# The sample's step, state and column of y computed among the gate units, and a new order at the start of the tail

### Which function is being tuned?

```python
def _mixer_output(x, o_attn, g, y_ssd, z, ssd_norm_w, w_out):
    lead = x.shape[:-1]
    a = o_attn.reshape(lead + (D_ATTN,)).astype(jnp.float32) * jax.nn.silu(g.astype(jnp.float32))
    s = _rmsnorm(y_ssd.reshape(lead + (D_SSD,)).astype(jnp.float32)
                 * jax.nn.silu(z.astype(jnp.float32)), ssd_norm_w)
    mixed = jnp.concatenate([a, s], axis=-1).astype(x.dtype)
    return x + mixed @ w_out
...
    dt = jax.nn.softplus(dt_raw.astype(jnp.float32) + dt_bias.astype(jnp.float32))
    a = -jnp.exp(a_log.astype(jnp.float32)).reshape(N_GROUPS, HEADS_PER_GROUP)
...
        h = h * jnp.exp(dtt * a)[..., None, None] + jnp.einsum(
            'bgrp,bgn->bgrpn', xt.astype(jnp.float32) * dtt[..., None], bt)
        return h, jnp.einsum('bgrpn,bgn->bgrp', h, ct)
...
    y = y + d_skip.astype(jnp.float32).reshape(N_GROUPS, HEADS_PER_GROUP)[..., None] * xs.astype(jnp.float32)
```

### What was edited?

The sample's step, state and column of y move from the start of the tail into the slots of the gate units (`LAST_KV + 4` to `LAST_KV + 12`; the gate units are `LAST_KV + 1` to `+ 8`). They use space in `K_raw` and the bank `k_turn`, their loads are issued behind the last key-value unit, and the column is kept in `y_col` over the barrier. The tail starts with y times z. The squares are added on VectorE over the channel tiles before TensorE sums over partitions (3 matmuls in place of 24, which the trace records as 48). The loads of `st`, `skip_col` and `xs` leave the tail, and `w_out`'s first slab is loaded ahead of o. GpSimd does one power ahead of the wait for the means. The turns of o and their products with g go between output units 1 and 4; the output units use two banks in place of three.

```diff
+                if u == LAST_KV + 1:
+                    sp.wait_ge(mm_done, LAST_KV + 1)
+                    sp.dma_start(small[:, 0:1], scr["dtT"][:, C_S:C_S + 1], allow_slow_non_contiguous=True).then_inc(e_in, 16)
+                    for j, name in enumerate(("dt_bias", "a_log")):
+                        sp.dma_start(small[:, 1 + j:2 + j], io[name].rearrange("(h o) -> h o", o=1)).then_inc(e_in, 16)
+                    sp.dma_start(head_rows, io["head_rows"]).then_inc(e_in, 16)
+                    sp.dma_start(st, io["state_s"]).then_inc(e_state_in, 16)
+                if u == LAST_KV + 12:
+                    sp.wait_ge(e_vector_step, 6)
+                    sp.dma_start(io["ssm_s"], st).then_inc(one_state_stored, 16)
...
+                if u == LAST_KV + 5:
+                    act.wait_ge(e_in, 64)
+                    act.activation(small[:, 3:4], small[:, 2:3], ACTF.Exp).then_inc(e_scalar_step, 1)
+                    act.wait_ge(e_vector_step, 1)
+                    act.activation(small[:, 5:6], small[:, 5:6], ACTF.Exp, scale=-1.0).then_inc(e_scalar_step, 1)
+                if u == LAST_KV + 7:
+                    act.wait_ge(e_vector_step, 3)
+                    act.activation(small[:, 7:8], small[:, 6:7], ACTF.Ln).then_inc(e_scalar_step, 1)
+                if u == LAST_KV + 9:
+                    act.wait_ge(e_vector_step, 5)
+                    act.activation(factors[:, 1:2], small[:, 9:10], ACTF.Exp).then_inc(e_scalar_step, 1)
...
+                if u == LAST_KV + 6:
+                    pe.wait_ge(e_vector_step, 2)
+                    turn_bank_free(*last_use)
+                    for g in range(2):
+                        last = pe.matmul(row_b[:, g, :], one_wide[:, g, :], ident[:, :], start=True, stop=True)
+                    last.then_inc(e_array_step, 1)
+                if u == LAST_KV + 9:
+                    pe.wait_ge(e_vector_step, 5)
+                    pe.wait_ge(e_scalar_step, 4)
+                    for m in range(KT):
+                        last = pe.matmul(spread_f[:, m, :], head_rows[:, m, :], factors, start=True, stop=True)
+                    last.then_inc(e_array_step, 1)
+                if u == LAST_KV + 11:
+                    pe.wait_ge(e_vector_step, 6)
+                    for g in range(2):
+                        last = pe.matmul(row_c[:, g, :], one_wide[:, 2 + g, :], ident[:, :], start=True, stop=True)
+                    last.then_inc(e_array_step, 1)
...
+            def step_of_one():
+                dve.wait_ge(e_scalar_step, 3)
+                order(dve.tensor_tensor(small[:, 7:8], small[:, 7:8], small[:, 5:6], ALU.mult))
...
+                order(dve.scalar_tensor_tensor(out=factors[:, 0:1], in0=small[:, 4:5], scalar=0.0, in1=small[:, 7:8], op0=ALU.max, op1=ALU.add))
+                dve.wait_ge(e_scalar_step, 1)
+                dve.sem_inc(e_vector_step, 1)
+                dve.scalar_tensor_tensor(out=small[:, 9:10], in0=small[:, 3:4], scalar=-1.0, in1=factors[:, 0:1], op0=ALU.mult, op1=ALU.mult).then_inc(e_vector_step, 1)
...
+            def state_of_one():
+                dve.wait_ge(e_array_step, 2)
+                order(dve.tensor_copy(per_ch, spread_f))
+                order(dve.tensor_tensor(xdt, xs_sb[:, 0:KT], per_ch[:, :, 0:1].rearrange("p m o -> p (m o)"), ALU.mult))
+                dve.wait_ge(e_state_in, 16)
+                order(dve.tensor_tensor(st, st, spread(per_ch[:, :, 1:2].rearrange("p m o -> p (m o)"), NST), ALU.mult))
+                for g in range(2):
+                    order(dve.tensor_tensor(outer[:, half_of(g), :], spread(xdt[:, half_of(g)], NST), repeat(row_b[:, g, :], KT // 2), ALU.mult))
+                dve.tensor_tensor(st, st, outer, ALU.add).then_inc(e_vector_step, 1)
+            def column_of_one():
+                dve.wait_ge(e_vector_step, 6)
+                dve.wait_ge(e_array_step, 3)
+                for g in range(2):
+                    order(dve.tensor_tensor(outer[:, half_of(g), :], st[:, half_of(g), :], repeat(row_c[:, g, :], KT // 2), ALU.mult))
+                order(dve.tensor_reduce(y_col[:, :], outer, axis=AX.X, op=ALU.add))
+                order(dve.tensor_tensor(skipped_x, xs_sb[:, 0:KT], skip[:, :], ALU.mult))
+                order(dve.tensor_tensor(y_col[:, :], skipped_x, y_col[:, :], ALU.add))
...
+                if u == LAST_KV + 4:
+                    dve.wait_ge(e_in, 64)
+                    dve.wait_ge(x_kept, 2 * X_TILES)
+                    order(dve.tensor_tensor(small[:, 4:5], small[:, 0:1], small[:, 1:2], ALU.add))
+                    dve.scalar_tensor_tensor(out=small[:, 5:6], in0=small[:, 4:5], scalar=-1.0, in1=small[:, 4:5], op0=ALU.mult, op1=ALU.max).then_inc(e_vector_step, 1)
+                    dve.tensor_copy(one_wide, spread(xs_sb[:, KT:], P)).then_inc(e_vector_step, 1)
+                if u == LAST_KV + 6:
+                    dve.wait_ge(e_scalar_step, 2)
+                    dve.tensor_scalar(small[:, 6:7], small[:, 5:6], 1.0, None, ALU.add).then_inc(e_vector_step, 1)
+                if u == LAST_KV + 8:
+                    step_of_one()
+                if u == LAST_KV + 10:
+                    state_of_one()
+                if u == LAST_KV + 12:
+                    column_of_one()
...
-        out_banks = [ctx.enter_context(nc.psum_tensor(f"e_out{b}", [P, 512], F32)) for b in range(3)]
+        out_banks = [ctx.enter_context(nc.psum_tensor(f"e_out{b}", [P, 512], F32)) for b in range(2)]
+        bank_t = ctx.enter_context(nc.psum_tensor("e_bank_t", [P, 512], F32))
         row_q = [ctx.enter_context(nc.psum_tensor(f"e_row_q{b}", [P, 512], F32)) for b in range(2)]
-        bank_bc = ctx.enter_context(nc.psum_tensor("e_bank_bc", [P, 512], F32))
+        bank_o = ctx.enter_context(nc.psum_tensor("e_bank_o", [P, 512], F32))
...
-            sp.dma_start(ident[:, :], io["ident"]).then_inc(ident_in, 16)
-            sp.dma_start(st[:, :, :], io["state_s"]).then_inc(state_in, 16)
             sp.dma_start(zT[:, :, :], tiles(scr["zT"])).then_inc(z_in, 16)
             sp.dma_start(y_own[:, :, 0:OWN], tiles(scr["ysT"])).then_inc(y_in, 16)
-            sp.dma_start(skip_col[:, :], io["skip_col"]).then_inc(const_in, 16)
-            sp.dma_start(ssd_col[:, :], io["ssd_col"]).then_inc(const_in, 16)
+            load_w(0)
             sp.dma_start(o_tok[:, :, :], scr["o"]).then_inc(o_in, 16)
             sp.dma_start(gT[:, :, :], tiles(scr["gT"])).then_inc(g_in, 16)
-            load_w(0)
             load_w(1)
...
-            act.wait_ge(step_in, 48)
-            act.activation(small[:, 3:4], small[:, 2:3], ACTF.Exp).then_inc(rate_exp, 1)
-            act.wait_ge(abs_ready, 1)
-            act.activation(small[:, 5:6], small[:, 5:6], ACTF.Exp, scale=-1.0).then_inc(abs_exp, 1)
...
-            act.wait_ge(log_ready, 1)
-            act.activation(small[:, 7:8], small[:, 6:7], ACTF.Ln).then_inc(logged, 1)
+            act.wait_ge(u_ready, 1)
+            act.activation(square[:, :, :], zT[:, :, :], ACTF.Square).then_inc(squared, 1)
...
-            act.wait_ge(decay_ready, 1)
-            act.activation(factors[:, 1:2], small[:, 9:10], ACTF.Exp).then_inc(factors_ready, 1)
...
-            act.wait_ge(near_made, 1)
-            act.copy(biased[:, :], bank_n[0:H, 0:NP * P + 1]).then_inc(near_out, 1)
-            act.wait_ge(u_ready, 1)
-            act.activation(square[:, :, :], zT[:, :, :], ACTF.Square).then_inc(squared, 1)
             high_w(0)
-            act.wait_ge(a_ready, 4)
-            act.wait_ge(ones_set, 4)
-            act.copy(mix_hi[:, 0:KT, 0:OWN], mix[:, 0:KT, 0:OWN]).then_inc(high, 1)
             for part in range(2):
                 act.wait_ge(s_ready, (part + 1) * KT // 2)
                 some = slice(KT + part * KT // 2, KT + (part + 1) * KT // 2)
                 act.copy(mix_hi[:, some, :], mix[:, some, :]).then_inc(high, 1)
             high_w(1)
+            act.wait_ge(near_made, 1)
+            act.copy(biased[:, :], bank_n[0:H, 0:NP * P + 1]).then_inc(near_out, 1)
             high_w(2)
+            act.wait_ge(a_ready, 4)
+            act.wait_ge(ones_set, 4)
+            act.copy(mix_hi[:, 0:KT, 0:OWN], mix[:, 0:KT, 0:OWN]).then_inc(high, 1)
             high_w(3)
...
-            dve.wait_ge(step_in, 48)
-            own(dve.tensor_tensor(small[:, 4:5], small[:, 0:1], small[:, 1:2], ALU.add))
...
-            dve.wait_ge(factors_spread, 1)
-            own(dve.tensor_copy(per_ch[:, :, :], spread_f))
-            own(dve.tensor_tensor(xdt[:, :], xs[:, 0:KT], per_ch[:, :, 0:1].rearrange("p m o -> p (m o)"), ALU.mult))
-            dve.wait_ge(state_in, 16)
-            own(dve.tensor_tensor(st[:, :, :], st[:, :, :], spread(per_ch[:, :, 1:2].rearrange("p m o -> p (m o)"), NST), ALU.mult))
-            dve.wait_ge(bc_made, 1)
...
-            for g in range(G):
-                own(dve.tensor_tensor(outer[:, group(g), :], spread(xdt[:, group(g)], NST), repeat(row_bc[:, 0, g, :], KT // G), ALU.mult))
```

(178 more changed lines are left out.)

31 lines of the change are left out of this document (9 added, 22 removed).

### What did one profiled run look like?

How to read it: one execution, slowest core, us unless ns; L and a number is a source line. 1 busy time by engine, 2 the same in 40 slices (tenths; PEclk the granted TensorE clock), 3 DMA queues, 4 the chain that set the end, 5 groups by cost and what they waited for, 6 DMA issues and landing times. The chain is left out here.

```text
span 1070.5 us, 18129 instructions; the slowest of 8 cores (1045.9 to 1070.5 us)
## 1 busy us (share of the span) xinstructions
PE 948.6 (89%) x7063; PEld 906.9 (85%) x7063; DVE 563.8 (53%) x1218; ACT 382.1 (36%) x641; POOL 178.4 (17%) x194
## 2 busy tenths in 40 slices
PE   3797889899998999798999999899999998864887
PEld 0576889899998999798999999899999997854867
DVE  3795656657635766544444544453444445315663
ACT  4742523234312433332343433333333346413311
POOL 0171000000000000233233142222222221000100
PEclk9998889999998999898999999998999999855799
DMA  6901132312131312204132230303030404119821
GB/s 165 249 1 56 54 90 63 111 56 72 40 117 52 79 54 80 96 21 145 57 123 61 74 105 6 113 20 111 6 119 6 119 7 148 55 33 262 270 94 65
DMA packets 64580, 92.48 MB, mean 86 GB/s; under 512 B 10735, under 2 KB 57759, under 8 KB 61024
## 3 DMA queue, kind: packets, MB, share of 16 engines
q1 hardware_dynamic: 59528, 90.63, 28.8%
q10 hardware_dynamic: 4968, 0.70, 0.4%
HBM read 80.39 MB, written 19.85 MB: 94 GB/s over the span
## 5 line engine op out<-in xcount | busy, mean ns | idle before, releaser
L974 PE MATMUL bank<-p_w_hi,p_K_hi 128*128 128x256 f32 (+1 forms) x704 | 206.2, 293 | 0.0
L974 PE MATMUL bank<-p_w_hi,p_K_lo 128*128 128x256 f32 (+1 forms) x704 | 200.7, 285 | 0.0
L974 PE MATMUL bank<-p_w_lo,p_K_hi 128*128 128x256 f32 (+1 forms) x704 | 200.4, 285 | 0.0
L974 PE MATMUL bank<-p_K_hi,p_w_hi 128*128 128x258 f32 (+5 forms) x592 | 187.8, 317 | 13.4 <-DVE p_K_lo L1219 7.2
L974 PE MATMUL bank<-p_K_hi,p_w_lo 128*128 128x258 f32 (+5 forms) x592 | 183.8, 310 | 0.0
L974 PE MATMUL bank<-p_K_lo,p_w_hi 128*128 128x258 f32 (+5 forms) x592 | 183.6, 310 | 0.0
L974 PEld LDWEIGHTS bank<-p_w_hi,p_K_hi 128*128 128x128 f32 (+1 forms) x704 | 132.8, 189 | 0.5
L974 PEld LDWEIGHTS bank<-p_w_lo,p_K_hi 128*128 128x128 f32 (+1 forms) x704 | 132.8, 189 | 0.0
L974 PEld LDWEIGHTS bank<-p_w_hi,p_K_lo 128*128 128x128 f32 (+1 forms) x704 | 132.7, 188 | 0.0
L974 PEld LDWEIGHTS bank<-p_K_hi,p_w_hi 128*128 128x128 f32 (+1 forms) x592 | 112.8, 190 | 18.6 <-issue 16.4
L974 PEld LDWEIGHTS bank<-p_K_hi,p_w_lo 128*128 128x128 f32 (+1 forms) x592 | 112.6, 190 | 2.8 <-issue 1.6
(11 more groups left out here) (295 smaller groups left out, 1800.9 us busy)
## 6 DMA issues: line engine op xcount, KB each, us to landing
p_w_raw<-w_slabs SPq DMA_DIRECT2D x26, 1024.0 KB, 5.8
p_table<-bias SPq DMA_DIRECT2D x16, 545.5 KB, 4.6
e_w_lo_raw<-w_outT SPq DMA_DIRECT2D x8, 1024.0 KB, 8.8
p_K_lo_raw<-xT SPq DMA_DIRECT2D x3, 1536.0 KB, 22.3
bias<-rows SPq DMA_DIRECT2D x8, 384.0 KB
p_F_lo_raw<-xT SPq DMA_DIRECT2D x2, 1408.0 KB, 20.4
bias<-rows SPq DMA_DIRECT2D x8, 321.0 KB
p_table<-bias SPq DMA_DIRECT2D x16, 160.0 KB, 5.1
```

The source lines that it names most:

```text
L974: last = pe.matmul(out, left, right, start=k == 0 and i == 0, stop=k == KT - 1 and i == 2)
```

### How long did it take before?

| what | us |
|---|---|
| median of 3 runs (1075.16 to 1127.6) | 1076.43 |
| the profiled execution's own time | 1072.24 |
| its span (slowest core, core 5) | 1070.5 |
| last normalised o in `project` / first DMA issue of `tail` | 954.6 / 959.6 |
| VectorE, state and column of y in the tail (from `per_ch` to y's column) | 976.2 to 983.6 |
| first matmul of output unit 0 | 1004.4 |
| exponential of the sample's scores | 1023.9 |
| issue of x's load, of the last values, of w 3 | 988.0, 994.2, 998.8 |

### Faster or slower?

The edit cost 0.71% of the run time.

The changed kernel takes 1081.64 us (median; lowest 1078.75) where the kernel before took 1075.05 us beside it: a ratio of 1.0071 with a 95% interval of 1.0045 to 1.0097, so 0.7% slower, about 7.6 us. The ratio leaves out the executions in the chip's slower state (one of the six of each kernel), so it is not the quotient of the two medians. Run a second time beside the last experiment it stood at 1.0107 (1.0066 to 1.0148). The two measurements used different runs of the kernel before (medians 1075.05 and 1078.47 us), so kernels are compared by ratio and not by microseconds from one measurement to the other.

A forecast was written before the change was run, and what follows sets the result against it. The prediction took the tail to be bound first by the sample's chain and 48 matmuls, then by loads. 10 us lost in the projection less 4 us won gave 6 us slower: 1082 us, range 1067 to 1093 us.

The forecast's parts named there:

- 10 us lost at the end of the projection: Last attention turns: moved work enters TensorE's order and VectorE's state work precedes the last bias add; 10 us lost.
- 4 us won in the tail: Tail, at the exponential of the sample's scores: 3 to 4 us of gain left, the rest unchanged.
- the spreading matmuls: End of the projection: the moved matmuls enter TensorE's own order, 3.5 us.
- the turns of B and C: End of the projection: these moved turns also enter TensorE's own order, 2 us.
- the state's 5 us on VectorE: End of the projection: state work comes ahead of the last bias add, for which the next mix waits; 5 us.
- 12 foreseen: Tail start: y times z should start about 12 us earlier, when y has landed.
- 17 foreseen: Tail: with the 48 matmuls gone, output unit 0 should start about 17 us earlier.
- 10 foreseen: Tail: the add of unit 0 needs x, behind the same queue only 0.5 MB lighter; some 10 us earlier.
- the new order then gives lead back: Tail before the scores: four multiplies of o (2.7 us and hand-overs), ScalarE's copy of a (1.9 us), cast of w (1.9 us).

The follow-up runs named there:

- the last experiment: The changed kernel with the state's update and column two slots later and C turned together with B at the sixth slot; ratio 1.0038 to the kernel before.

### Why the prediction held, and which of its terms were off

The prediction was 1082 us, 6 us slower, as 10 us lost at the end of the projection less 4 us won in the tail. The kernel took 1081.64 us, 0.7% slower (1.0045 to 1.0097). The direction held, and so did the mechanism in outline: the moved work lengthens a chain through TensorE, and most of the tail's lead is given back. That the sum came out so close is in part luck: both terms were too large and their errors partly cancelled, and beside other runs of the kernel before the same kernel took 1087.63 us (1.0107).

**The main cause: the moved work lengthens the end of the projection by 7 us.** The last attention turns are a chain through TensorE, and the sample's step lies in it. From the last gate tile to the last normalised o the cores take 37.3 us (median; 37.9 in a second profile) where they took 30.5; with the moved work left out they take 30.7 us and the kernel stands at 1.0012 of the one before (0.9975 to 1.0049). The term was 10 us; it measured 7, and at most 1 more in the gate units before them (39.6 to 39.9 us against 38.7, but 39.4 without the moved work).

**What makes up the 7 us.** The prediction said that the spreading matmuls enter TensorE's own order (3.5 us), with the turns of B and C (2 us), and that the state's 5 us on VectorE hold back a bias add and with it the next mix (the product of probabilities and values, from which an o is made). By the profiles there are three parts.

- The spreading matmuls delay the first of these mixes by about 1.9 us (they took 3.54 us in the tail before, which the prediction had carried over). The wait of 1.1 us ahead of them is not added: the mix had a wait of 1.09 us there before. The same mix is also held by VectorE, where the bias adds that it needs end 1.2 us later behind the moved step (on core 1, 5.3 us after the last gate tile for 4.1), so taking away the matmuls alone would probably give back less than 1.9 us; no run did that.
- The state costs about 3.1 us, and only half of that step was foreseen: C's turn on TensorE also waits for the state and stands ahead of the mix. With the state moved behind the bias adds alone, that turn waited 5.18 us, one interval between two o shrank by 3.1 us, the next grew by 5.6 us, and the kernel stayed at 1.0103. Only with C turned early as well did the interval stay short (10.2 us, not 13.3), and the stretch fell from 37.9 to 34.9 us.
- TensorE's lower clock adds about 1.8 us, for which the prediction had no term. The first mix takes 3.6 us (median; 4.3 in the second profile) where it took 2.4, and 2.3 with the moved work left out. The second interval is 10.2 us at a granted clock of 0.50 even without the state in its way, and its median was 9.5 us before, when not all cores stood at 0.50 there.

**The step that failed: the 3 to 4 us of gain left in the tail.** Its first part went as predicted. Counted from the tail's start, y times z begins 13 us earlier (12 foreseen), output unit 0 starts 15 us earlier (17 foreseen; 29.5 for 44.7 us, median over the cores), and the first add to x comes 10 us earlier in one profile of the change and 7 in the other (10 foreseen). In both profiles VectorE's wait for that add ends on every core with x's load (0.65 to 8.13 us of wait), which comes behind the same full queue. Before, x had landed 43 us after the tail's start (its issue plus the time to landing, median over the cores) and the first add came at 51; now the add comes as x lands, at 41 or 44 us. So x itself is hardly earlier, and its landing bounds what the lead can be worth. That the new order then gives lead back was foreseen too, but not that next to nothing is left: the exponential of the sample's scores comes 3.4 or 0.5 us earlier in the two profiles, and the tail ends at 103.1 or 106.1 us where it ended at 105.0. With the moved work left out, and so with the change in the tail alone, the kernel was level with the one before, not 4 us faster.

**Where the tail's lead went.** VectorE now multiplies the turned o by g between the adds and the scores (four operations of 0.68 us) and then waits 3.77 us while ScalarE copies a and casts w behind it. With the cast alone put ahead of that copy, the way from the first add to the exponential shrank from 19.5 to 16.0 us, the tail ended at 99.5 us and the kernel stood at 1.0014 of the one before (0.9978 to 1.0051). So the order of two instructions on an engine that had idled for 12.5 us was worth, by the middle of the intervals, most of what the change was slower by. From the exponential to the end the tail takes 42.0 us (median over the cores), 1 us more than before (40.9); with the cast ahead of the copy it takes 40.2 us, so that microsecond went with the same order.

**What stays open.** No experiment changed when x lands, so its bound on the first add is read from the traces and not tested. Nor did a run take away the spreading matmuls or the lower clock alone: these two sizes are read from the profiles.

### What carries over to other kernels?

Work moved off a critical chain into another stage is free only if no engine of that stage has the stage's own chain behind it in program order: look at what follows each moved instruction on every engine, not only at how idle the engine is. Compare the granted clock of the stretch before and after, before putting all of its growth down to the added work. A wait for a moved result can stand in two queues at once, and moving it out of one alone shows it in the other. When a chain is shortened ahead of a stretch that waits for loads, count the gain at the first operand that the queue still holds back, and order the instructions behind it on the helper engines (here a cast ahead of a copy) before counting on more.

### What did the runs show of the hardware?

**The clock of the last attention turns.** Before the change the same program ran this stretch at two levels on different cores. The windows view (busy time and count of each engine, then granted clock, DMA share, GB/s) of the kernel before, on core 3 and on core 5:

```profile
909.00:932.00 23.00, 17.77 (x128) 15.16 (x127) 8.90 (x37) 8.87 (x16) 0.00 (x0) 1.00 0.02 7
...
922.00:955.00 33.00, 28.07 (x130) 24.90 (x129) 8.91 (x37) 8.87 (x16) 0.00 (x0) 0.62 0.01 5
```

and of the changed kernel on core 3:

```profile
923.00:961.00 38.00, 31.35 (x149) 27.72 (x148) 16.98 (x57) 8.85 (x17) 0.00 (x0) 0.60 0.06 18
```

Two of the eight cores kept 2.4 GHz to the end (22.1 us from the last gate tile to the last o), five fell on the way and ended at 1.2 GHz (30 to 32 us), and one fell and rose again (26.8 us). In the first profile of the change all eight were at 1.2 GHz (0.50) from the first o on; with the moved work left out two cores kept 2.4 GHz again. The same mix of 18 matmuls takes 2.33 us at 1.00 and 4.26 us at 0.50. Most of the 7 us above are not this: the one core whose first mix ran at 0.50 before took 32.1 us, and a core of which that holds after the change took 38.3. What decides which core keeps its clock was not tested. The Trainium skill, page "TensorE: Matmul & The Clock Gate", section "What's actually happening", says that the clock is at one of two levels, half or full, and that activity releases it. On the two levels the trace agrees, with 1.00 or 0.50 where a window lies wholly on one side, and mixed values such as 0.62 where it spans both.

**DMA issues take an engine's own time.** ScalarE on core 1 after the change, four small loads (13 KB in all) between two pieces of its work:

```profile
985.17 0.67 ACTq L1868 DMA_DIRECT2D e_qk<-q_own  x1
985.87 1.18 ACTq L1869 DMA_DIRECT2D e_qk<-k_own  x1
987.08 4.58 ACTq L1870 DMA_DIRECT2D e_v_new<-v_own  x1
991.70 1.03 ACTq L1871 DMA_DIRECT2D e_of_head<-of_head  x1
992.77 1.90 ACT L1864 CAST e_w_hi<-e_w_lo_raw 128x2048 fp32r<-128x2048 f32 x1 [5.69 <-issue]
```

While the DMA engines were full (busy share 0.97 from 985 to 993 us), issuing them took 7.5 us, and the first cast of w stood 5.69 us behind. The first add to x waited for x's load all the same, so at that add this was probably hidden; it was not tested. The Trainium skill, page "DMA: Bandwidth & Descriptors", section "Issuing engines are not separate DMA queues", says that issuing from several engines saves only the sequencer's time, usually small beside the transfer itself. For one of these loads the issue was not small here: 4.58 us for 4 KB.
